# Expert stage in plain fp32 on four column groups, with eight modulation units moved ahead of the output projection

## What was changed

The splits into H and L, and the hi and lo halves of x and of the hidden rows, are gone from the expert stage. Weights stay fp32 in a ring of twelve buffers that covers `raw`, H and L; its first six can be loaded once `raw` frees them, the other six once the projection ahead of the stage has used its last unit. Tokens stand in three groups of 32. One matmul takes 32 tokens as weights and streams 256 fp32 columns; four of them, one on each column group of the array, make up the 512 gate and 512 up columns (or the 1024 down columns). Each group of tokens is gathered and scattered with an indirect DMA of its own in pieces of 1 KB, so that VectorE can transpose 32 x 32 blocks in place of TensorE's transposes. An expert now holds 96 tokens before the overflow path runs, in place of 128. Modulation units 32 to 39 are loaded ahead of the output projection's weights and computed ahead of that projection, which waits for their rows.

```diff
-WIN, WOUT, MOE0, WF, MOE1, END = 0, 10, 14, 110, 114, 210
+CAP = 96
+GROUPS = 3
+WIN, WOUT, WF, END = 0, 10, 14, 18
...
-    return g + sum(n for n, a in zip(PLAIN_N, PLAIN_BEFORE) if g >= a)
+    return spot(g if g < WF else g - WF + 62)
+
+
+def loads_seen(l, m):
...
         h = place("h", 3 * D, f32, [3, D])
         o_th, o_tl = at[0], at[0] + 12 * D
         hTh = place("hTh", 3 * D, f32r, [8, TOK])
         hTl = place("hTl", 3 * D, f32r, [8, TOK])
+        xT = place("xT", 1536, f32, [2, GROUPS, 256], over=o_th)
+        hT = place("hT", 768, f32, [2, GROUPS, 128], over=o_th + 6144)
...
-                    sp.wait_ge(done, n if i is None else i * 12 + n)
+                    sp.wait_ge(*freed(r - RAW))
                 dst = raw[:, r % RAW, :]
                 sp.dma_start(dst.rearrange("p (k n) -> p k n", k=k) if k else dst, src).then_inc(s_raw[r % RAW], 16)
+
+            def load_expert(l, e, at, u, i=None):
+
+                m = transfer(at, u)
+                if m >= RING:
+                    done, n = expert_freed(l, m - RING)
+                    sp.wait_ge(done, n if i is None else i * 4 + n)
+                elif m < RAW:
+                    sp.wait_ge(*freed(spot(STREAM[l] + m) - RAW))
+                else:
...
+                sp.dma_start(wring[:, m % RING, :], expert_src(l, e, (0, 2, 1, 3, 4, 5)[u])).then_inc(s_raw[m % RING], 16)
...
-            mod_loads(12, 32)
+            mod_loads(12, 40)
             wout = w_out_even[0].rearrange("(p k) n -> p k n", p=128)
             for j in range(4):
                 load(ring(WOUT + j), wout[:, :, 256 * j:256 * j + 256], k=8)
-            mod_loads(32, 40)
-            for l, base in enumerate((MOE0, MOE1)):
+            for l in range(2):
                 def loads_of(e, at, i=None):
-                    for j in range(4):
...
+                    for u in range(4):
+                        load_expert(l, e, at, u, i)
+                    for u in range(4, 6 if at else 4):
+                        load_expert(l, e - 1, at - 1, u, i)
...
@@ -560,32 +608,34 @@
                             out=xs, out_offset=bass.IndirectOffsetOnAxis(ap=di[:, 3 * k + t:3 * k + t + 1], axis=0),
                             in_=h[:, t, :], in_offset=None, bounds_check=SLOTS - 1, oob_is_err=False).then_inc(s_xsc, 16)
                 def gather(e):
-                    pool.indirect_dma_start(
-                        out=(xg, xg1)[e % 2][:], out_offset=None, in_=xs,
-                        in_offset=bass.IndirectOffsetOnAxis(ap=gtab[:, e:e + 1], axis=0),
-                        bounds_check=SLOTS - 1, oob_is_err=False).then_inc(s_xg[e % 2], 16)
+                    for s in range(GROUPS):
+                        pool.indirect_dma_start(
+                            out=xg3[e % 2][:, s, :], out_offset=None, in_=xs4,
+                            in_offset=bass.IndirectOffsetOnAxis(ap=stab[:, 16 * s + e:16 * s + e + 1], axis=0),
...
-                        in_=yrow[:], in_offset=None, bounds_check=SLOTS - 1, oob_is_err=False).then_inc(s_ysc, 16)
+                    pool.wait_ge(s_yev, NE * l + e + 1)
+                    for s in range(GROUPS):
+                        pool.indirect_dma_start(
+                            out=ysl4, out_offset=bass.IndirectOffsetOnAxis(ap=stab[:, 16 * s + e:16 * s + e + 1], axis=0),
+                            in_=yrow3[:, s, :], in_offset=None, bounds_check=4 * SLOTS - 1, oob_is_err=False).then_inc(s_ysc, 16)
...
-                        pool.wait_ge(s_xtp, NE * l + e + 1)
+                        pool.wait_ge(s_xT, NE * l + e + 1)
...
+                    for q in range(32, 40):
+                        plain(q, 7 - (q - 32) // 4)
...
                     pe.wait_ge(s_tl, 6)
+                    pe.wait_ge(s_pev, 7)
                     project(WOUT, 0)
-                    for q in range(32, 38):
-                        plain(q, 4 + (q - 32) // 4)
...
-                if l == 0:
-                    for q in range(38, 40):
-                        plain(q, 5)
-                    pe.wait_ge(s_pev, 7)
...
+
...
-                def x_transposes(e, i=None):
-                    pe.wait_ge(s_xg[e % 2], count(16 * ((NE // 2 - 1 + e % 2) * l + (e + 1) // 2), i, 8))
-                    v = (xg, xg1)[e % 2][:].rearrange("p (c k) -> p k c", k=8)
-                    for k in range(8):
-                        last = nc.tensor.transpose(ps[:, k // 4, 128 * (k % 4):128 * (k % 4) + 128], v[:, k, :], ident)
-                    last.then_inc(s_xtp, 1)
+                def wait_load(m, i):
+                    pe.wait_ge(s_raw[m % RING], count(16 * loads_seen(l, m), i, 8))
...
-                            last = mm(ps[:, k // 4, 128 * (k % 4):128 * (k % 4) + 128], v[t][:, k, :], oh[:, t, :], t == 0, t == 2)
+                            last = mm(ps[:, k // 4, 128 * (k % 4):128 * (k % 4) + CAP], v[t][:, k, :], oh[:, t, :], t == 0, t == 2)
                     last.then_inc(s_xtp, 1)
 
-                def hid_transposes(e, i=None):
-                    pe.wait_ge(s_hid, count(NE * l + e + 1, i, 1))
-                    v = hid[:].rearrange("p (c k) -> p k c", k=4)
+                def into_hidden(e, half, i=None):
+
+
+                    m = transfer(e, 2 * half)
+                    wait_load(m, i)
+                    wait_load(m + 1, i)
+                    w = wring[:, m % RING:m % RING + 2, :].rearrange("p g (k n) -> p k g n", k=4)
                     for k in range(4):
-                        last = nc.tensor.transpose(ps[:, 4, 128 * k:128 * k + 128], v[:, k, :], ident)
-                    last.then_inc(s_htp, 1)
-
-                def into_hidden(e, u, i=None):
-
-                    n = first_of(e) + u
-                    pe.wait_ge(s_lo, count(base + n + 1, i, 6))
-                    wh, wl = hi_lo(n, 4)
-                    xc = slice(128 * (e % 2), 128 * (e % 2) + 128)
-                    for k in range(4):
-                        kk = 4 * (u % 2) + k
-                        last = mm3(ps[:, 2 + u // 2, :], hTh[:, kk, xc], hTl[:, kk, xc], wh[:, k, :], wl[:, k, :],
-                                   kk == 0, kk == 7)
-                    last.then_inc(s_unit, 1)
-
-                def out_of_hidden(e, u, i=None):
-
-                    n = first_of(e + 1) + 4 + u if e + 1 < NE else 6 * NE - 2 + u
-                    pe.wait_ge(s_lo, count(base + n + 1, i, 6))
-                    wh, wl = hi_lo(n, 2)
+                        kk = 4 * half + k
+                        for s in range(GROUPS):
+                            for j in range(4):
+                                last = mm(hid_ps[32 * j:32 * j + 32, s, :, :], xT[:, e % 2, s, 32 * kk:32 * kk + 32],
+                                          w[:, k, :, 128 * j:128 * j + 128], kk == 0, kk == 7)
+                    last.then_inc(s_pair, 1)
+
+                def out_of_hidden(e, half, i=None):
+
+                    m = transfer(e, 4 + half)
+                    wait_load(m, i)
+                    w = wring[:, m % RING, :].rearrange("p (k n) -> p k n", k=2)
                     for k in range(2):
-                        kk, hk = 2 * u + k, 4 * (e % 2) + 2 * u + k
-                        for o in range(2):
-                            last = mm3(ps[:, 5 + o, :], hTh[:, hk, 256:384], hTl[:, hk, 256:384],
-                                       wh[:, k, 512 * o:512 * o + 512], wl[:, k, 512 * o:512 * o + 512], kk == 0, kk == 3)
-                    last.then_inc(s_unit, 1)
+                        kk = 2 * half + k
+                        for s in range(GROUPS):
+                            for j in range(4):
+                                last = mm(ps[32 * j:32 * j + 32, 5 + s, 0:256], hT[:, e % 2, s, 32 * kk:32 * kk + 32],
+                                          w[:, k, 256 * j:256 * j + 256], kk == 0, kk == 3)
+                    last.then_inc(s_dn, 1)
 
                 def expert(e, i=None):
-                    pe.wait_ge(s_xtl, count(2 * (NE * l + e + 1), i, 2))
+                    pe.wait_ge(s_xT, count(NE * l + e + 1, i, 1))
                     if e or l:
-                        pe.wait_ge(s_sg, count(NE * l + e, i, 1))
+                        pe.wait_ge(s_hid, count(NE * l + e, i, 1))
                     into_hidden(e, 0, i)
                     into_hidden(e, 1, i)
-                    if e + 1 < NE:
-                        x_transposes(e + 1, i)
-                    if e or l:
-                        pe.wait_ge(s_hid, count(NE * l + e, i, 1))
-                    into_hidden(e, 2, i)
-                    into_hidden(e, 3, i)
                     if e:
-                        pe.wait_ge(s_htl, count(NE * l + e, i, 1))
+                        pe.wait_ge(s_hT, count(NE * l + e, i, 1))
...
-                            pe.wait_ge(s_yev, count(2 * (NE * l + e - 1), i, 2))
+                            pe.wait_ge(s_yev, count(NE * l + e - 1, i, 1))
                         out_of_hidden(e - 1, 0, i)
-                    hid_transposes(e, i)
```

(236 more changed lines are left out.)

128 lines of the change are left out of this document (54 added, 74 removed).

## The program it belongs to

```python
def ada_params(cond, w_mod_l, b_mod_l):
    m = jax.nn.silu(cond) @ w_mod_l + b_mod_l
    return jnp.split(m, 6, axis=-1)

def hier_moe(h, w_rg, b_rg, w_re, b_re, w_gate, w_up, w_down):
    x = h.reshape(-1, D)
    g_prob = jax.nn.softmax(x @ w_rg + b_rg); g_p, g_idx = lax.top_k(g_prob, 1)
    # two of the four experts of the chosen group
    e_p, e_idx = lax.top_k(jax.nn.softmax(e_sel, axis=-1), TOP_K_IN_GROUP)
    weights = g_p * e_p / jnp.sum(e_p, axis=-1, keepdims=True)
    ...
    hid = jax.nn.silu(jnp.einsum('nd,edf->nef', x, w_gate)) * jnp.einsum('nd,edf->nef', x, w_up)
    hid = hid * combine[:, :, None]
    return jnp.einsum('nef,efd->nd', hid, w_down)

for l in range(DEPTH):          # l = 0: even_mixer, l = 1: fourier_mix
    y = y + g1 * mixer(modulate(rms_norm(y, norm1_g[l]), sh1, sc1))
    y = y + g2 * hier_moe(modulate(rms_norm(y, norm2_g[l]), sh2, sc2), ...)
```

## Where the time went without the edit

| what | value |
|---|---|
| median of three runs | 1113.73 us (1108.72 to 1120.33) |
| profiled execution | 1114.68 us, span 1112.7 us |
| busy: PE / DVE / ACT / POOL | 84% / 71% / 55% / 25% of the span |
| chain that ended last: PE / DVE / DMA | 76% / 8% / 7% |
| granted TensorE clock, mean | 0.914 |
| DMA moved | 314.25 MB, 282 GB/s mean over the span |

### Its profile

How to read it: one execution, slowest core, us unless ns; L and a number is a source line. 1 busy time by engine, 2 the same in 40 slices (tenths; PEclk the granted TensorE clock), 3 DMA queues, 4 the chain that set the end, 5 groups by cost and what they waited for, 6 DMA issues and landing times.

```text
span 1112.7 us, 14261 instructions
## 1 busy us (share of the span) xinstructions
PE 936.2 (84%) x5274; PEld 766.6 (69%) x5274; DVE 788.0 (71%) x780; ACT 614.1 (55%) x709; POOL 280.5 (25%) x241
## 2 busy tenths in 40 slices
PE   5799888499839999999999329994899999999970
PEld 2699844397637888888887115883688888888850
DVE  0698787743647989898987181246679989898946
ACT  1543355412426887878786031133477878878731
POOL 3267432300410212212122330003311222212014
PEclk9899978789869999999999759995899999999995
DMA  9956288640886999999999992022889999999905
GB/s 368 307 202 238 85 303 315 238 170 2 347 350 230 361 388 384 377 381 373 372 369 364 303 355 114 1 77 97 296 299 381 369 374 374 375 381 373 384 34 189
DMA packets 82239, 314.25 MB, mean 282 GB/s; under 512 B 16243, under 2 KB 35035, under 8 KB 57488
## 3 DMA queue, kind: packets, MB, share of 16 engines
q1 hardware_dynamic: 59840, 272.12, 65.4%
q0 software_dynamic: 17184, 39.35, 9.6%
q10 hardware_dynamic: 5168, 2.15, 0.7%
HBM read 308.48 MB, written 25.32 MB: 300 GB/s over the span
## 4 chain that ended last, share of the span: by engine, by line
PE 76%; DVE 8%; DMA 7%; ACT 4%; issue 3%; POOL 1%; ACTq 1%; SPq 0%; POOLq 0%; DVEq 0%
PE ps L618 70%; PE ps L915 2%; DMA xs<-h,di 2%; PE ps L932 1%; DMA raw<-in_w_in_even 1%; DMA raw<-in_w_mod 1%; DMA gb<-ysl,di 1%; DMA ysl<-yrow,gtab 1%; DVE y L1794 1%; DMA par<-modd 1%; PE ps L676 1%; ACT H L1124 1%; ACTq L1108 0%; DVE rt L1374 0%; DVE gb L1791 0%
## 5 line engine op out<-in xcount | busy, mean ns | idle before, releaser
L1482 DVE TENSOR_TENSOR L<-raw,H 128x2048 fp32r<-128x2048 f32 x144 | 329.9, 2292 | 70.0 <-ACT H L1124 66.6
L618 PE MATMUL ps<-H,hTh 128*128 128x512 f32 (+1 forms) x912 | 330.6, 362 | 6.5 <-DVE hTl L1733 4.1
L1124 ACT ACTIVATE H<-raw 128x2048 fp32r<-128x2048 f32 x144 | 276.3, 1919 | 94.0 <-PE ps L618 86.8
L618 PE MATMUL ps<-L,hTh 128*128 128x512 f32 (+1 forms) x912 | 324.3, 356 | 0.0
L618 PE MATMUL ps<-H,hTl 128*128 128x512 f32 (+1 forms) x912 | 324.1, 355 | 0.0
L618 PEld LDWEIGHTS ps<-H,hTh 128*128 128x128 f32 x912 | 176.7, 194 | 31.2 <-issue 5.3
L618 PEld LDWEIGHTS ps<-L,hTh 128*128 128x128 f32 x912 | 175.8, 193 | 23.2
L618 PEld LDWEIGHTS ps<-H,hTl 128*128 128x128 f32 x912 | 176.3, 193 | 21.5
L570 POOL DMA_INDIRECT ysl<-yrow,gtab x32 | 43.7, 1367 | 437.6 <-ACT yrow L1321 409.9
L1482 DVE TENSOR_TENSOR Lx<-raw,Hx 128x2048 fp32r<-128x2048 f32 x48 | 109.9, 2289 | 9.0 <-ACT Hx L1124 9.0
L1124 ACT ACTIVATE Hx<-raw 128x2048 fp32r<-128x2048 f32 x48 | 92.1, 1919 | 36.0 <-PE ps L618 34.9
(11 more groups left out here) (249 smaller groups left out, 1170.0 us busy)
## 6 DMA issues: line engine op xcount, KB each, us to landing
raw<-in_w_gate_exp SPq DMA_DIRECT2D x64, 1024.0 KB, 7.1
raw<-in_w_up_exp SPq DMA_DIRECT2D x64, 1024.0 KB, 7.2
raw<-in_w_down_exp SPq DMA_DIRECT2D x64, 1024.0 KB, 8.2
raw<-in_w_mod SPq DMA_DIRECT2D x48, 1024.0 KB, 8.3
raw<-in_w_in_even SPq DMA_DIRECT2D x10, 1024.0 KB, 14.2
par<-modd POOLq DMA_DIRECT2D x10, 1024.0 KB, 8.7
raw<-in_w_out_even SPq DMA_DIRECT2D x4, 1024.0 KB, 10.4
raw<-in_w_fnet SPq DMA_DIRECT2D x4, 1024.0 KB, 17.8
```

Of the source, the lines that this page charges most:

```text
L618: return nc.tensor.matmul(out, a, b, start=start, stop=stop)
L1124: nc.scalar.activation(hi_lo(n, 1)[0][:, 0, :], raw[:, r % RAW, :], ACT.Copy).then_inc(s_hi, 1)
L1482: nc.vector.tensor_tensor(b[:, 0, :], raw[:, ring(base + n) % RAW, :], a[:, 0, :].bitcast(f32), ALU.subtract).then_inc(s_lo, 1)
```

## Measured

Faster: a run takes 7.1% less time than it did.

The kernel after takes 1035.38 us (median of four runs, 1033.74 to 1040.78), 0.9289 of the time before, 95% interval 0.9222 to 0.9356. The kernel before now has four runs too, the three above and one of 1119.68 us, and a median of 1116.70 us, so the kernel after is 81 us faster. The forecast was 1087 us with a range of 1062 to 1116: right in direction, 52 us too slow. The profiled execution has a span of 1032.0 us against 1112.7, 80.7 us less.

The account below looks back on a forecast made before the run. The prediction took TensorE, never idle in the expert stage, as the bound, with the DMA limit close. Its terms, 11 + 12 + 8 - 4 = 27 us saved, gave 1087 us, range 1062 to 1116.

Parts of the forecast that it names:

- the price of a quad: Expert stage, TensorE: 0.48 us for four column-group matmuls, so 17.4 us an expert against 17.76, some 11 us over 32 experts.
- the other terms: Outside the steady expert period: about 12 us saved in layer 0, 8 us in layer 1, about 4 us lost before the projection.
- The terms for the start of the stages: Start of both expert stages: shorter scatter wait and expert 0 complete during it, about 12 us and 8 us saved.
- 12 us saved in layer 0: Start of layer 0's expert stage: scatter 8 us less, three gathers 5 us, expert 0 complete during the wait; about 12 us.
- 8 us in layer 1: Start of layer 1's expert stage: 8 us more saved.
- 4 us lost ahead of the projection: Before the output projection: 8 MB go ahead of its weights and their rows ahead of its start, about 4 us lost.
- moving eight modulation units out of the way: Start of layer 0's expert stage: units 32 to 39 gone and the ring full, estimated 8 us less for the scatter.
- the DMA limit close: Expert stage: DMA engines busy for 0.99 at 378 GB/s, so their limit lies close to TensorE's 17.76 us an expert.
- the ring of twelve to cover it: Expert stage loads: the ring starts two experts ahead, which covers a DMA rate below the need.
- The strongest way to the other side: Expert stage: quads sustain only 0.52 us, 18.7 us an expert; 30 us lost against 16 won, 1128 us; slower by over 1%: 0.12.

## Afterwards

### Why the prediction was right in direction and wrong in size

**Main cause.** The kernel is 81 us faster (1035.4 us against 1116.7) mainly because TensorE, which is never idle in the steady expert stage of either kernel, needs 15.56 us for an expert where it needed 17.76. Over 32 experts that is 70 us. Adding TensorE work to the kernel after shows that TensorE is the limit there: twelve transposes an expert put back cost 46 us, and the work of a fourth group of 32 tokens cost 162 us.

**The step that failed: the price of a quad.** The prediction read two modulation units (32 records, 16 matmuls, four quads of four 256-column fp32 matmuls) in 1.93 us, divided by four, and got 0.48 us a quad and 17.4 us an expert. That left only 11 us for 32 experts. The quad takes 0.432 us in the stage (4320 records of 8 a quad in 233.34 us). The 1.93 us of a short run hold a fixed part besides. The kernel before shows this by itself in three rows of TensorE's timeline, all three at a granted clock of 1.00:

```profile
186.40 1.07 PE L618 MATMUL ps<-raw,cS 128*32 128x256 f32 x16
...
195.49 1.93 PE L618 MATMUL ps<-raw,cS 128*32 128x256 f32 x32
...
280.16 5.39 PE L618 MATMUL ps<-raw,cS 128*32 128x256 f32 x96
```

The second run has 16 records more than the first and takes 0.86 us more, the third has 64 more than the second and takes 3.46 us more: 0.43 us a quad both times, and some 0.2 us that are paid once a run. (What those are, no run shows. Two other runs of 32 records nearby took 2.59 and 2.73 us, with a granted clock of 0.73 and 0.69 in their stretches, so the clock must be read with such a row too.) By the difference of the rows the sum would have had 36 x 0.43 = 15.5 us an expert and 32 x 2.26 = 72 us in place of 11, which with the other terms gives about 1026 us. The measured 1035 lie above that mainly by 8 us in the stretches behind the stages, told below.

**Where the 2.2 us an expert come from.** The streaming alone is the same in both kernels: 72 matmuls of 512 columns are 36,864 columns, and 36 quads, each streaming 256 columns in four passes with its four matmuls side by side, are 36,864 too, 15.36 us at 2.4 GHz, the level that the granted clock of 1.00 stands for in this stage. The four passes are what the page "FP8 and Floating Point Precision" of the Trainium skill gives for true fp32 (section TensorE Precision Notes); this trace agrees, since 0.432 us at 2.4 GHz are 1037 columns, 4 x 256 and a little. What went is TensorE time beyond the streaming. The transposes on TensorE, now done by VectorE, were 1.4 us of the period before, and twelve of them put back cost 1.58 us. The rest, 0.6 us in that run, is closer packing: 36 matmuls in a row took 8.20 us before, 0.228 us each against 0.213 for 512 columns, while four matmuls on separate column groups took 0.432 us against 0.427. That the exchange of weights hides better on column groups fits these figures, but no run took it apart.

**The terms for the start of the stages came out right in sum, in part by luck.** The prediction had 12 us saved in layer 0, 8 us in layer 1 and 4 us lost ahead of the projection, 16 in all; the marks of the two traces give 23 and 7 us saved and 11 lost, 19 in all. Two of the three terms were too small, and their errors largely cancel. The prediction also called this the larger part of the gain, and it is less than a quarter of it. The reason given, that moving eight modulation units out of the way frees the DMA engines, is right as a mechanism: the scatter that TensorE had waited for took 18.8 us before and 4.2 us after, and 22.7 us with the units put back. But it carried little of the gain: with these units put back and all else kept, the kernel took 1040.8 us, 5 us more, with the intervals overlapping. The router's logits then came 16 us earlier than in the kernel after, and TensorE waited 15.6 us for the gathered rows instead. What hides the wait is that expert 0, picked in SBUF, is now worked off whole ahead of it. The prediction left out the stretches behind the stages, which are 8 us longer in all. Of these, 6 us lie behind the second stage: 1.6 in the last scatters and gathers, and 4.6 behind VectorE's last instruction, with the cause open.

**The loads.** The prediction called the DMA limit close, from a busy share of 0.99 at 378 GB/s, and trusted the ring of twelve to cover it. The second half held. With at most six transfers ahead the loads set the pace at 16.4 us an expert and the kernel took 1058.1 us; with a third of TensorE's work left out it took 1017.3 us, TensorE waiting for loads at 414 GB/s. So the loads need 16.4 us where TensorE needs 15.56. Over 16 experts that is a shortfall of some 14 us, and twelve buffers, the loads of two experts, cover it. The first half read too much from the share: at 17.76 us an expert such loads have 1.4 us to spare, although their share stood at 0.99.

**The strongest way to the other side** was 0.52 us a quad from many short matmuls and weight loads, and 1128 us. It did not come. The way in which the change does lose is the number of groups, which the prediction did not price: with the TensorE work of 128 tokens an expert, as before, the stage takes 20.7 us an expert and the kernel 1197 us. Before, one matmul served up to 128 tokens; now each group of 32 has its own and adds 5.2 us an expert. The cut to 96 tokens is thus a condition of the gain, and it holds only while no expert has more.

### What to carry to other kernels

Take the price of a pipelined instruction from the difference between a long and a short run of it, never from one run divided by its count; on a limit that repeats a thousand times a fixed 0.2 us turned 70 us into 11. Before trading one form of a matmul for another, count the columns streamed in each: where they are equal, what is left to gain is the time around the columns, here transposes and gaps between matmuls, and the number of token groups decides its sign. A DMA busy share near 1 was no proof here that the rate was at its top; divide what was moved by the period and see whether it is just what was used.

### What the runs showed of the hardware

The busy share of the DMA engines hardly tells rates apart near its top: 0.87 at 321 GB/s (four groups of tokens), 0.99 at 378 (before), 1.00 at 392 (transposes put back), 1.01 at 412 (after) and 1.02 at 414 with TensorE waiting for loads. In the first three the rate times the period of an expert is 6.7 MB, what the expert uses (321 x 20.72 us, 378 x 17.76, 392 x 17.14): there TensorE set the rate. 414 GB/s was the most that an expert stage moved over 200 us. The page "Perfetto Trace Analysis" of the Trainium skill, section Roofline, says that a single core may pull more than its share of 358 GB/s and is bounded by its 16 DMA engines at about 435 GB/s; the 414 measured here with one core running lie between the two.

The indirect transfers did not grow with their number: in three pieces of 1 KB rows the software queue moved the same 17,184 packets over the kernel as with rows of 4 KB, 39.39 MB against 39.35, for 10.5% of the engines' time in the shorter span against 9.6%.
